# Tile 0 finished inside the experts' program: last two expert blocks added by a row table, then scaled, turned and multiplied there

## The edit

The first token tile (128 rows) is loaded from `mixed_residual` once the first 30 of the 32 blocks have landed, and the scatters of the last two blocks wait until that load is in. VectorE compares the two blocks' row ids with the ids 0 to 127, which gives a table of 88 x 128 zeros and ones for each; TensorE multiplies the tables with the blocks' rows, in plain float32, and VectorE adds the result to the tile. The tile's two normalisations, its turn, its split and its 24 value products are now in `experts`. The tile is no longer loaded when all scatters have landed; tiles 1 and 2 are loaded there instead, tiles 3 to 7 in `project_second`, which starts with tile 1 alone. The order of the turns there changes, so that tile 2 is turned in the middle of tile 1's products and tile 7 in the middle of tile 5's. The turn that makes the row of `norm_mix_pre_2` moves ahead of the last expert's down products, with its copy.

```diff
@@ SyncE, experts
+            for s in range(2):
+                sp.wait_ge(y_out[s], 16 * (EXPERTS // 2 - 1))
+            m.combined_rows.load(sp, 0)
...
             sp.wait_ge(y_out[1], 16 * (EXPERTS // 2))
             sp.wait_ge(y_out[0], (count + EXPERTS // 2) * 16)
             sp.sem_inc(waited_rows, 1)
-            for t in range(2):
+            for t in range(1, 3):
                 m.combined_rows.load(sp, t)
@@ GpSimd, experts
+                if b == EXPERTS - S:
+                    pool.wait_ge(m.combined_rows.tile_in[0], 16)
                 put_rows(pool, b % S, ids_of(b))
@@ TensorE, experts
+            for k in range(KT):
+                into = ps_gate if k < FE else ps_up
+                last = nc.tensor.transpose(into[:, k % FE * P:(k % FE + 1) * P], m.gamma_cols[:, k * P:(k + 1) * P], m.ident[:])
+            last.then_inc(row_turned, 1)
             down(EXPERTS - 1)
+            def first_tile(s, start, stop):
+                for half in range(2):
+                    last = nc.tensor.matmul(ps_x[:, half * FE:(half + 1) * FE, :], in_tile[:, s, :],
+                                            y[:, s, half * BANK:(half + 1) * BANK], start=start, stop=stop)
+                return last
+            for s in range(S):
+                b = EXPERTS - S + s
+                pe.wait_ge(in_tile_done, s + 1)
+                pe.wait_ge(y_left, b + 1)
+                pe.wait_ge(y_right, b + 1)
+                last = first_tile(s, s == 0, s == S - 1)
+            last.then_inc(placed_mm, 1)
...
+            pe.wait_ge(norms.scaled_done, 1)
             for k in range(KT):
-                last = nc.tensor.transpose(ps_x[:, k, :], m.gamma_cols[:, k * P:(k + 1) * P], m.ident[:])
-            last.then_inc(row_turned, 1)
+                last = nc.tensor.transpose(ps_x[:, k, :], norms.first_scaled[:, k * P:(k + 1) * P], m.ident[:])
+            last.then_inc(norms.turned, 1)
+            pe.wait_ge(norms.out_done, 1)
+            for k in range(KT):
+                if k % 2 == 0:
+                    m.value_ring.arrived(pe, k // 2, 0)
+                last = product(nc, ps_y[:, 0, :], (m.second_blocks.high_part[:, k, 0:P], m.second_blocks.rest_part[:, k, 0:P]),
+                               m.value_ring.parts(k // 2, k % 2), start=(k == 0), stop=(k == KT - 1))
+            last.then_inc(norms.v_mm, 1)
@@ ScalarE, experts
+            m.norms.first_scalar(act, (rows_added, count + 1))
+            for n in range(2, KT // 2):
+                m.value_ring.high(act, n, 0, first=True)
+            act.wait_ge(m.norms.turned, 1)
+            nc.scalar.activation(m.second_blocks.tile(m.second_blocks.high_part, 0), ps_x[:].rearrange("p (q k) c -> p q k c", q=2),
+                                 ACT.Copy).then_inc(m.norms.hT_high_done, 1)
@@ VectorE, experts
+            for s in range(S):
+                mark_rows(s, ids_of(EXPERTS - S + s), s)
             y_half(EXPERTS - 1)
+            dve.wait_ge(m.combined_rows.tile_in[0], 16)
+            dve.wait_ge(placed_mm, 1)
+            add_rows()
...
+            m.norms.first_vector(dve, between=lambda: m.value_ring.rest(dve, 0, 0))
+            m.value_ring.rest(dve, 1, 0)
+            dve.wait_ge(m.norms.hT_high_done, 1)
+            nc.vector.tensor_tensor(m.second_blocks.tile(m.second_blocks.rest_part, 0), ps_x[:].rearrange("p (q k) c -> p q k c", q=2),
+                                    m.second_blocks.tile(m.second_blocks.high_part, 0).bitcast(F32), ALU.subtract) \
+                .then_inc(m.norms.out_done, 1)
+            for n in range(2, KT // 2):
                 m.value_ring.rest(dve, n, 0)
@@ project_second
-            for t in range(2, TT):
+            for t in range(3, TT):
                 m.combined_rows.load(sp, t)
...
-            turned_behind = {0: (2,), 1: (3, 4), 2: (5,), 3: (6,)}
-            for t in range(2):
-                turn(t)
-            for t in range(TT):
-                values(t, between=TT - 1 if t == 4 else None)
+            turned_behind = {1: (3,), 2: (4,), 3: (5,), 4: (6,)}
+            turned_within = {1: 2, 5: TT - 1}
+            turn(1)
+            for t in range(1, TT):
+                values(t, between=turned_within.get(t))
...
-            for t in range(AT_ONCE):
-                weigh(t)
-            for t in range(AT_ONCE):
-                first_final_norm(t)
-                first_next_norm(t)
-            leave(0)
+            weigh(1)
+            first_final_norm(1)
+            first_next_norm(1)
```

More of the change, by code:

```diff
@@ L1539, in load, with __init__, first_scalar, first_vector @@
         sp.dma_start(self.m.res[:, t, :], self.m.mixed_dram[t * P:(t + 1) * P, :]).then_inc(self.tile_in[t], 16)
+class TokenNorms:
+    def __init__(self, nc, m):
+        self.nc, self.m = nc, m
+        self.squares = at_row(nc, m, "norm3_squares", 4, [P, D])
+        self.first_scaled = at_row(nc, m, "norm3_first_scaled", 18, [P, D])
+        stats = at_row(nc, m, "norm3_first_stats", 36, [P, 8])
+        self.totals, self.rms, self.rstd = ([stats[:, 2 * i + n:2 * i + n + 1] for n in range(2)] for i in range(3))
+        self.rstd_square = stats[:, 6:7]
+        self.squared = [m.sem(f"{name}_squared") for name in ("final", "norm3")]
+        self.rms_done = [m.sem(f"{name}_rms_done") for name in ("final", "norm3")]
+        self.rstd_done = [m.sem(f"{name}_rstd_done") for name in ("final", "norm3")]
+        self.normed = m.sem("final_normed")
+        self.scaled_done = m.sem("norm3_scaled_done")
+        self.weighted = m.sem("final_weighted")
+        self.square_done = m.sem("final_rstd_square_done")
+        self.both_done = m.sem("both_rstd_done")
+        self.row_ready = m.sem("norm3_gamma_row_ready")
+        self.turned = m.sem("norm3_turned")
+        self.hT_high_done = m.sem("norm3_high_done")
+        self.out_done = m.sem("norm3_out_done")
+        self.v_mm = m.sem("value_mm")
+    def first_scalar(self, act, ready):
+        nc, m = self.nc, self.m
+        act.wait_ge(*ready)
+        nc.scalar.activation(self.squares[:], m.res[:, 0, :], ACT.Square, accum_out=self.totals[0]).then_inc(self.squared[0], 1)
+        act.wait_ge(self.squared[0], 1)
+        nc.scalar.activation(self.rms[0], self.totals[0], ACT.Sqrt, bias=m.eps[:], scale=1.0 / D).then_inc(self.rms_done[0], 1)
+        act.wait_ge(self.weighted, 1)
+        nc.scalar.activation(self.squares[:], self.first_scaled[:], ACT.Square, accum_out=self.totals[1]) \
+            .then_inc(self.squared[1], 1)
+        act.wait_ge(self.squared[1], 1)
+        act.wait_ge(self.square_done, 1)
+        nc.scalar.activation(self.rms[1], self.totals[1], ACT.Sqrt, bias=m.eps[:], scale=self.rstd_square) \
+            .then_inc(self.rms_done[1], 1)
+    def first_vector(self, dve, between):
+        nc, m = self.nc, self.m
+        dve.wait_ge(m.final_in, 16)
+        nc.vector.tensor_tensor(self.first_scaled[:], m.res[:, 0, :], m.final_row[:], ALU.mult).then_inc(self.weighted, 1)
+        dve.wait_ge(self.rms_done[0], 1)
+        nc.vector.reciprocal(self.rstd[0], self.rms[0]).then_inc(self.rstd_done[0], 1)
+        dve.wait_ge(self.rstd_done[0], 1)
+        nc.vector.scalar_tensor_tensor(out=self.rstd_square, in0=self.rstd[0], scalar=1.0 / D, in1=self.rstd[0],
+                                       op0=ALU.mult, op1=ALU.mult).then_inc(self.square_done, 1)
+        between()
+        dve.wait_ge(self.weighted, 1)
+        nc.vector.tensor_scalar(m.res[:, 0, :], self.first_scaled[:], self.rstd[0], None, ALU.mult).then_inc(self.normed, 1)
+        dve.wait_ge(self.rms_done[1], 1)
+        nc.vector.reciprocal(self.rstd[1], self.rms[1]).then_inc(self.rstd_done[1], 1)
+        dve.wait_ge(self.rstd_done[1], 1)
+        nc.vector.tensor_tensor(self.rstd[1], self.rstd[1], self.rstd[0], ALU.mult).then_inc(self.both_done, 1)
+        dve.wait_ge(self.both_done, 1)
+        dve.wait_ge(self.normed, 1)
+        dve.wait_ge(self.row_ready, 1)
+        nc.vector.scalar_tensor_tensor(out=self.first_scaled[:], in0=self.first_scaled[:], scalar=self.rstd[1],
+                                       in1=m.gamma_row[:], op0=ALU.mult, op1=ALU.mult).then_inc(self.scaled_done, 1)
@@ L1828, in experts @@
         ps_x = mem.enter_context(nc.psum_tensor("x_ps", [P, KT, P], F32))
+        mem.enter_context(nc.psum_tensor("expert_gap_ps", [P, BANK], F32))
         ps_gate = mem.enter_context(nc.psum_tensor("expert_gate_ps", [P, BANK], F32))
@@ L1832, in experts @@
         ps_y = mem.enter_context(nc.psum_tensor("y_ps", [P, 2, BANK], F32))
+        m.norms.first_values = ps_y[:, 0, :]
         x_turned = sem("x_turned")
@@ L1843, in experts @@
         y_right = sem("y_right")
+        spare = taken.data[:, R - 1, :]
+        id_as_float, shifted = spare[:, 0:1], spare[:, 8:12]
+        in_tile = spare[:, 256:512].rearrange("p (s c) -> p s c", s=S)
+        id_done, shift_done = sem("row_id_as_float"), sem("row_id_shifted")
+        in_tile_done = sem("rows_in_first_tile")
```

(113 more changed lines are left out.)

## The computation

```python
x = x + hierarchical_moe(rmsnorm(x, norm2_g), ...)   # out.at[row_tok].add(ys * row_w)
x = rmsnorm(x, final_g)                              # end of the first block
h = rmsnorm(x, norm_mix_pre_2)                       # start of the second block
q, k, v, u, gates = split(h @ w_in_2)                # v: 512 columns
```

## Where the time went without the edit

| | before |
|---|---|
| median of 3 runs (lowest to highest) | 2429.93 us (2427.37 to 2431.07) |
| profiled execution, its own time | 2427.47 us |
| span of the profile | 2425.5 us |
| TensorE (PE) busy | 2309.6 us, 95% |
| VectorE (DVE) busy | 1759.6 us, 73% |
| ScalarE (ACT) busy | 1141.9 us, 47% |
| GpSimd (POOL) busy | 394.4 us, 16% |

### Profiler output for the unedited kernel

The page is one execution under the profiler, slowest core; times in us unless marked ns, Lnnn a source line. Parts: engine busy times, 40 slices in busy tenths (PEclk is TensorE's granted clock), DMA queues, the critical chain, the costliest instruction groups (busy, mean ns, idle before and its releaser), DMA issues. The chain is left out here.

```text
span 2425.5 us, 28709 instructions
## 1 busy us (share of the span) xinstructions
PE 2309.6 (95%) x10892; PEld 1757.3 (72%) x10892; DVE 1759.6 (73%) x1970; ACT 1141.9 (47%) x1413; POOL 394.4 (16%) x276
## 2 busy tenths in 40 slices
PE   7999999959999999996999999999989999998998
PEld 6777566836666666665878886677868888887887
DVE  5552587368999998887874445745689999887877
ACT  4221123227777777776534436812354443433434
POOL 3110100011222322221030001300023323310000
PEclk8999999969999999998999999999989999999999
DMA  5112033369999999996423324042212322317784
GB/s 171 48 44 73 18 119 139 134 237 337 379 372 372 367 362 372 367 351 225 145 96 113 131 72 154 2 174 104 79 52 87 96 78 87 94 46 248 233 290 157
DMA packets 212721, 426.00 MB, mean 176 GB/s; under 512 B 19478, under 2 KB 124950, under 8 KB 196200
## 3 DMA queue, kind: packets, MB, share of 16 engines
q1 hardware_dynamic: 203368, 407.35, 47.0%
q0 software_dynamic: 9216, 16.81, 3.0%
HBM read 373.48 MB, written 59.76 MB: 179 GB/s over the span
## 5 line engine op out<-in xcount | busy, mean ns | idle before, releaser
L143 PE MATMUL up_ps<-blocks_high,up_operand_high 128*128 128x512 f32 x616 | 240.9, 391 | 3.3 <-PEq L3324 3.3
L145 PE MATMUL up_ps<-blocks_high,up_operand_rest 128*128 128x512 f32 x616 | 240.6, 391 | 0.0
L1524 DVE TENSOR_TENSOR expert_rest<-expert_early_raw,expert_high 128x2048 fp32r<-128x2048 f32 x75 | 170.7, 2290 | 22.6 <-ACT expert_high L1518 21.8
L1961 POOL DMA_INDIRECT mixed_residual<-y_rows,row_ids x32 | 104.1, 3254 | 425.0 <-DVE y_rows L1904 425.0
L1518 ACT ACTIVATE expert_high<-expert_early_raw 128x2048 fp32r<-128x2048 f32 x75 | 143.3, 1913 | 25.3 <-DMA expert_early_raw<-in_w_up_dram 9.8
L1524 DVE TENSOR_TENSOR expert_rest<-expert_raw,expert_high 128x2048 fp32r<-128x2048 f32 x60 | 136.4, 2290 | 21.8 <-ACT expert_high L1518 21.4
L3790 DVE TENSOR_TENSOR up_operand_rest<-res,up_operand_high 128x512 fp32r<-128x512 f32 x152 | 141.7, 943 | 3.4 <-ACT up_operand_high L3746 3.4
L1524 DVE TENSOR_TENSOR expert_rest<-res,expert_high 128x2048 fp32r<-128x2048 f32 x57 | 129.6, 2290 | 18.0 <-ACT expert_high L1518 17.7
L2812 DVE TENSOR_TENSOR second_op_rest<-res,second_op_high 128x512 fp32r<-128x512 f32 x98 | 74.3, 761 | 94.0 <-ACT second_op_high L2620 94.0
L144 PE MATMUL up_ps<-plain_blocks_rest,up_operand_high 128*128 128x512 f32 x352 | 137.9, 392 | 0.0
L143 PEld LDWEIGHTS up_ps<-blocks_high,up_operand_high 128*128 128x128 f32 x616 | 116.3, 189 | 27.9 <-issue 3.6
(11 more groups left out here) (504 smaller groups left out, 6097.7 us busy)
## 6 DMA issues: line engine op xcount, KB each, us to landing
expert_early_raw<-in_w_gate_dram SPq DMA_DIRECT2D x27, 1024.0 KB, 24.8
expert_early_raw<-in_w_up_dram SPq DMA_DIRECT2D x24, 1024.0 KB, 23.0
expert_early_raw<-in_w_down_dram SPq DMA_DIRECT2D x24, 1024.0 KB, 25.1
expert_raw<-in_w_down_dram SPq DMA_DIRECT2D x22, 1024.0 KB, 24.0
res<-in_w_up_dram SPq DMA_DIRECT2D x88, 256.0 KB, 3.9
expert_raw<-in_w_up_dram SPq DMA_DIRECT2D x21, 1024.0 KB, 24.3
res<-in_w_gate_dram SPq DMA_DIRECT2D x20, 1024.0 KB, 25.3
res<-gated_products SPq DMA_DIRECT2D x77, 256.0 KB, 3.0
```

What stands on the lines that cost most here:

```text
L143: nc.tensor.matmul(out, w_high, x_high, start=start, stop=False, skip_group_check=goes_on)
L145: return nc.tensor.matmul(out, w_rest, x_high, start=False, stop=stop, skip_group_check=goes_on)
L1524: self.nc.vector.tensor_tensor(self.rest_part[:, s, :], self.raw[n % RAW_SLOTS], self.high_part[:, s, :].bitcast(F32), ALU.subtract).then_ ...
L1961: pool.indirect_dma_start(m.mixed_dram, bass.IndirectOffsetOnAxis(ap=ids, axis=0), y[:, s, :], None, bounds_check=SEQ - 1, oob_is_err=Fals ...
```

## On the chip

Slower: a run takes 0.85% more time than it did.

| | before | after |
|---|---|---|
| median of 5 runs | 2431.07 us | 2450.80 us |
| lowest to highest | 2427.37 to 2431.99 us | 2446.42 to 2456.80 us |
| profiled execution, its own time | 2427.47 us | 2450.80 us |
| span of the profile | 2425.5 us | 2449.0 us |

The ratio is 1.0085, 95% interval 1.0072 to 1.0098: the change made the kernel slower, by some 20 us, nearly three times what was forecast.

A forecast was written before the change was run, and what follows sets the result against it. TensorE was taken to bound the kernel nearly everywhere, the change acting in its one long hole. A loss of 6 us, plus about 1.5 for the half clock, less about 0.5 of slack, gave 7 us: 2437 us, range 2430 to 2443.

The forecast's parts named there:

- Tile 0's value products come earlier: After the last expert product: tile 0's value products start near 1131.4, 7.4 us earlier, and end near 1139.
- two passes of 0.43 us each: Estimate for the four plain fp32 products replacing the wait for the last scatters; they run to about 1120.2.
- The program border is a barrier: After tile 0's products: tile 1's scaling starts only behind the border, its value products near 1151.5; a loss of 6 us.
- 1.5 us more for the slower clock behind the hole: TensorE after the new hole ahead of tile 1's value products: half clock costs about 1.5 us.
- 1.8 were reckoned: At the border: tile 0's products end near 1139, tile 1's scaling starts near 1140.8.
- Slack behind: Behind the new hole and its half clock: slack gives back about 0.5 us of the loss.
- The way to the other side: ScalarE and VectorE prepare tile 1 during tile 0's products; values continue near 1143.4, about 2427 us; faster given 0.18.
- The 1.6 us that the prediction read at the border ahead of the experts' program: GpSimd's second gather, waiting for no data, started over 1.6 us after the last load issue; read as a barrier.

## Looking back

### Why the prediction was right in its direction and wrong in its size

Forecast was 2437 us, 6 to 7 us slower, in a range of 2430 to 2443; measured were 2450.8 us, 19.7 us more than the kernel before. Of these, 15.1 us were lost between TensorE's last expert product and the first pooling product, which is called the stretch here.

- **Tile 0's value products come earlier: right.** The prediction had them 7.4 us earlier, against the end of the last expert product; the trace has 6.5. The four plain float32 products, which add the last two blocks to tile 0, were reckoned at two passes of 0.43 us each, 3.4 us, and took 3.60 us at a granted clock of 1.00; that is 0.90 us for each, about four times the 0.23 us at which the rounded products ahead of them follow one another. The Trainium skill, "FP8 and Floating Point Precision", section "TensorE Precision Notes", counts four passes for a true float32 product. The trace agrees with it. What was overlooked is a ScalarE table load of 1.28 us ahead of tile 0's first root, on the path, although a root had been run some 11 us earlier.
- **The program border is a barrier, and takes the gain back: right.** The border is the place where the experts' program ends and the next one begins. VectorE stood idle for 6.6 us until tile 0's last product was done, and began tile 1's scaling at 1144.95; before, tile 1 was scaled beside tile 0. From there to tile 1's value products 10.7 us were predicted and 10.4 measured. Forecast was a loss of 6 us up to there, and 1.5 us more for the slower clock behind the hole. Measured were 6.3 us (tile 1's products begin 5.3 us later, and tile 2's turn of 1.0 us, which stood ahead of them, now stands inside them) and 1.9 us (a clock of 0.77 for 8.2 us), and 8.0 us in all at the first product of the column pairs. That tile 1's products began 34.9 us after the last expert product, where the forecast comes to 34.8, is partly luck: tile 0's products began 1.0 us later than forecast and took 0.9 us longer, and the border cost 0.3 us where 1.8 were reckoned. With the value products alone put back behind the border the kernel took 2442.2 us, 8.6 us less than with the change.
- **"Slack behind" of 0.5 us would give a part back: this step failed.** The prediction put 0.5 us of gain on what follows; measured were 7.1 us of loss. It treated that part as full TensorE work that only moves, and did not price the new order of the turns (the transposes of the tiles), which is part of the change. The change turns tile 7 in the middle of tile 5's value products instead of tile 4's, so one tile's products fewer (5.5 us) stand between that turn and the first product with a mixed block, which needs all tiles and a chain of VectorE sums, and which starts 22.7 to 23.3 us after tile 7's split in every profile. That room was nearly used up before: the product waited 1.05 us. It now waits 5.91, and some 5 us behind it run at a clock of 0.53 instead of 1.00, 2.4 us more. With the order of the turns alone changed in the kernel before, the kernel went from 2430.1 to 2437.5 us and showed the same wait of 5.9 us, with no border moved; with the order alone put back in the changed kernel the wait fell to 1.1 us and the kernel took 2445.8 us.
- **The way to the other side**, ScalarE and VectorE preparing tile 1 during tile 0's products, did not happen: ScalarE was idle for the whole of tile 0's 8.5 us of products, and the border held both.

The main cause is thus twofold. Of 15.1 us lost in the stretch, about 8 come from the border between tile 0's products and tile 1's scaling and about 7 from the later turn of tile 7; undone one at a time, they gave back 8.6 and 5.0 us. With both undone the kernel took 2437.0 us, 13.8 us less than the change; it still scales tile 0 alone ahead of the border, where the kernel before scaled tiles 0 and 1 together. Some 4 to 5 us between the medians lie outside the stretch, and their cause stays open.

### What to carry to other kernels

Work moved ahead across a program border gains only for itself: whatever used to run beside it on other engines, here tile 1's scaling, which began 6.6 us after VectorE had become free, now stands behind it, so price the first thing on the far side as well as the thing moved. When a change reorders steps, look for the consumer that needs the last of them and how long it already waits; a wait of 1.05 us ahead of the first mixed product said that this place had no room for a turn 5.5 us later. Count a long idle hole twice, once for itself and once for the lower clock behind it: behind the waits of 5.1 and 3.6 us it cost 1.9 us, behind the wait of 5.9 us 2.4, while behind the wait of 1.05 us the clock stayed at 1.00.

### What the runs showed of the hardware

- The border between these two programs is cheap in itself and strict: with tile 0's value products back in the second program VectorE's first instruction behind the border came 0.32 us after its own last one, while in the changed kernel it came 6.61 us after, about 0.3 us behind the end of TensorE's last product. The 1.6 us that the prediction read at the border ahead of the experts' program was not the price of this one.
- A root run early on ScalarE did not save the table load at the root that counts. The kernel before had one load (1.28 us at 1117.38) between its experts and its first tile, with its early root behind the loop for further blocks, which is empty here; with the early root ahead of that loop there are three:

```profile
1114.70 1.28 ACT L2231 ACT_TABLE_LOAD   x1
...
1121.14 1.28 ACT L183 ACT_TABLE_LOAD   x1
...
1126.37 1.28 ACT L1572 ACT_TABLE_LOAD   x1
```

The first is that of the early root, the second comes at the first copy behind the loop, the third at the root that needs it. The instruction ahead of the third load ends at 1126.35, the load starts at 1126.37, and the root follows it at 1127.66, so the switch cost 1.3 us here. The Trainium skill, "ScalarE: Activation LUTs", section "What ACT_TABLE_LOAD costs", gives 1283 ns for the load and about as much again for a drain. The load's 1.28 us agrees, and of the drain nothing shows in this trace.
